# Scaling and shifting a projection operand: split by tile or split by columns

## What was changed

Before, a tile's 288 columns were scaled and shifted by one engine, in two instructions (256 prompt columns, 32 sample columns): ScalarE had tile 3 of layer 0 and tiles 1, 3 and 5 of layer 1, VectorE the other twelve. After, ScalarE scales and shifts the 256 prompt columns of all sixteen tiles and VectorE the 32 sample columns of all sixteen. The rounding of a tile waits for both.

```diff
 def shifted(k):
     act.wait_ge(sem("x_scaled"), KD * SHIFTED[l, which] + k + 1)
-    for g, t0, n in GRP:
-        a = hT[:, k * T + t0:k * T + t0 + n]
-        last = A(a, a, ACT.Identity, scale=gain[l][:, which, k, g:g + 1],
-                 bias=mods[l][:, 24 * which + k, g:g + 1])
-    last.then_inc(sem("shifted_by_scalar"), 1)
+    a = hT[:, k * T:k * T + GRP[0][2]]
+    A(a, a, ACT.Identity, scale=gain[l][:, which, k, 0:1], bias=mods[l][:, 24 * which + k, 0:1]
+      ).then_inc(sem("prompt_shifted"), 1)

 def rounded(k):
-    act.wait_ge(sem("shifted_by_scalar" if k in mine else "shifted_by_vector"),
-                shifted_before(l, which, k) + 1)
+    for kind in ("prompt_shifted", "sample_shifted"):
+        act.wait_ge(sem(kind), KD * SHIFTED[l, which] + k + 1)
     A(hi[:, k * T:(k + 1) * T], hT[:, k * T:(k + 1) * T], ACT.Copy).then_inc(sem("operand_hi"), 1)

 for k in range(KD + 1):
-    if k in mine:
+    if k < KD:
         shifted(k)
     if k == 6 and which == 0:
         round_weights((NP + KD) * l + 2)
     if k:
         rounded(k - 1)
...
 def shift(k):
     dve.wait_ge(sem("x_scaled"), before + k + 1)
-    for g, t0, n in GRP:
-        a = hT[:, k * T + t0:k * T + t0 + n]
-        last = v.tensor_scalar(a, a, gain[l][:, which, k, g:g + 1], mods[l][:, 24 * which + k, g:g + 1],
-                               ALU.mult, ALU.add)
-    last.then_inc(sem("shifted_by_vector"), 1)
+    g, t0, n = GRP[1]
+    a = hT[:, k * T + t0:k * T + t0 + n]
+    v.tensor_scalar(a, a, gain[l][:, which, k, g:g + 1], mods[l][:, 24 * which + k, g:g + 1],
+                    ALU.mult, ALU.add).then_inc(sem("sample_shifted"), 1)
...
-                    if k and k - 1 in mine:
+                    if 1 <= k <= KD:
                         shift(k - 1)
```

More of the change, by code:

```diff
@@ L145 @@
 TH = T + 2
[L148 to L159, removed]
 def ada_slabs(place):
@@ L1278, in round_tiles @@
             def round_tiles(l, which, hi):
-                mine = tiles_by_scalar(l, which)
                 act.wait_ge(sem("gain_ready"), NORMS[l, which] + 1)
@@ L1693, in modulate @@
                 r = RMS[l, name]
-                mine = [k for k in range(KD) if k not in tiles_by_scalar(l, which)]
                 def scale(k):
```

## The program it belongs to

```python
sh1, sc1, g1, sh2, sc2, g2 = [m[:, None, :] for m in jnp.split(mod, 6, axis=-1)]
h = _rms(x, p['norm1_w'][l]) * (1 + sc1) + sh1
...
proj = jnp.einsum('bld,dn->bln', h, p['w_in'][l])
```

## The kernel as it stood

| what | before |
|---|---|
| median of 3 runs | 1723.74 us (1720.69 to 1725.46) |
| profiled execution, its own time | 1720.09 us |
| span of the profiled execution | 1718.3 us |
| busy: TensorE / VectorE / ScalarE | 1662.6 / 1284.7 / 1045.1 us |
| share of TensorE in the chain that ended last | 89% |
| VectorE shift, L1706, ns min / median / max (half are 256 columns, half 32) | 290 / 350 / 413, 24 times |
| VectorE scale, L1699, 288 columns, median | 449 ns, 16 times |
| ScalarE rounding of a tile, L1296, 288 columns, median | 428 ns, 16 times |
| VectorE remainder of a tile, L1714, 288 columns, median | 449 ns, 16 times |
| ScalarE rounding of a weight tile, L1328, mean | 1055 ns, 58 times |

### Its profile

How to read it: one execution, slowest core, us unless ns; L and a number is a source line. 1 busy time by engine, 2 the same in 40 slices (tenths; PEclk the granted TensorE clock), 3 DMA queues, 4 the chain that set the end, 5 groups by cost and what they waited for, 6 DMA issues and landing times.

```text
span 1718.3 us, 26287 instructions
## 1 busy us (share of the span) xinstructions
PE 1662.6 (97%) x9487; PEld 1387.1 (81%) x9487; DVE 1284.7 (75%) x1484; ACT 1045.1 (61%) x1177; POOL 94.7 (6%) x58
## 2 busy tenths in 40 slices
PE   5999999999989999999999999999999999999997
PEld 3888579999978866978888888888888788788885
DVE  2676346666465745588898898898898998988996
ACT  2453335444345443566777777777777777777774
POOL 0000100000000010000010010010010010100100
PEclk9999999999999999999999999999999999999998
DMA  9772455445446323589999999999999999999993
GB/s 365 284 297 81 156 201 188 166 155 190 163 153 242 124 80 114 202 302 358 377 347 384 358 363 390 366 366 383 344 392 386 342 374 379 347 396 357 362 378 117
DMA packets 111403, 486.70 MB, mean 283 GB/s; under 512 B 9974, under 2 KB 10134, under 8 KB 98912
## 3 DMA queue, kind: packets, MB, share of 16 engines
q1 hardware_dynamic: 106128, 475.71, 74.4%
q0 software_dynamic: 5200, 9.97, 2.0%
HBM read 480.66 MB, written 12.53 MB: 287 GB/s over the span
## 4 chain that ended last, share of the span: by engine, by line
PE 89%; DVE 5%; ACT 2%; issue 2%; DMA 1%; SPq 0%; POOL 0%; DVEq 0%; ACTq 0%; POOLq 0%
PE bank L1171 17%; PE bank L1150 11%; PE bank L1152 11%; PE bank L1151 11%; PE bank L675 8%; PE bank L677 7%; PE bank L676 7%; PE bank L720 2%; PE bank L683 2%; DVE u_lo L2249 2%; PE bank L1160 1%; PE bank L849 1%; PE bank L912 1%; PE bank L690 1%; ACT u_hi L1558 1%
## 5 line engine op out<-in xcount | busy, mean ns | idle before, releaser
L2249 DVE TENSOR_TENSOR u_lo<-xring,u_hi 128x2048 fp32r<-128x2048 f32 x335 | 764.3, 2289 | 92.8 <-ACT u_hi L1558 88.0
L1558 ACT ACTIVATE u_hi<-xring 128x2048 fp32r<-128x2048 f32 x335 | 640.6, 1915 | 51.3 <-PE bank L1171 48.4
L1150 PE MATMUL bank<-u_hi,hg_hi 128*128 128x512 f32 x896 | 362.4, 404 | 4.8 <-DVE u_lo L2249 4.8
L1152 PE MATMUL bank<-u_hi,hg_lo 128*128 128x512 f32 x896 | 350.7, 391 | 0.0
L1151 PE MATMUL bank<-u_lo,hg_hi 128*128 128x512 f32 x896 | 349.8, 390 | 0.0
L1150 PEld LDWEIGHTS bank<-u_hi,hg_hi 128*128 128x128 f32 x896 | 168.2, 188 | 41.8 <-DVE u_lo L2249 7.8
L1152 PEld LDWEIGHTS bank<-u_hi,hg_lo 128*128 128x128 f32 x896 | 168.2, 188 | 36.2
L1151 PEld LDWEIGHTS bank<-u_lo,hg_hi 128*128 128x128 f32 x896 | 168.7, 188 | 31.2
L675 PE MATMUL bank<-hm_hi,wm_hi 128*128 128x288 f32 x464 | 143.5, 309 | 10.0 <-DVE hm_lo L1714 6.9
L1171 PE MATMUL bank<-u_hi,at_hi 128*128 128x512 f32 x444 | 137.4, 391 | 2.1 <-DVE at_lo L2332 2.1
L676 PE MATMUL bank<-hm_hi,wm_lo 128*128 128x288 f32 x464 | 138.3, 298 | 0.0
(11 more groups left out here) (350 smaller groups left out, 2411.2 us busy)
## 6 DMA issues: line engine op xcount, KB each, us to landing
xring<-w_moe SPq DMA_DIRECT2D x336, 1024.0 KB, 7.2
ring<-w_ada SPq DMA_DIRECT2D x32, 1536.0 KB, 6.8
ring<-w_win SPq DMA_DIRECT2D x22, 1024.0 KB, 7.4
ring<-w_up SPq DMA_DIRECT2D x22, 1024.0 KB, 4.8
ring<-w_down SPq DMA_DIRECT2D x8, 1408.0 KB, 6.1
ring<-w_wo SPq DMA_DIRECT2D x8, 1024.0 KB, 4.8
ring<-w_wqb SPq DMA_DIRECT2D x2, 1152.0 KB, 6.3
ring<-w_wkvb SPq DMA_DIRECT2D x2, 1024.0 KB, 5.7
```

What stands on the lines that cost most here:

```text
L1150: mm(banks[p % 2][:, :], hg_hi[:, k], w_hi, start=k == 0, stop=False)
L1152: last = mm(banks[p % 2][:, :], hg_lo[:, k], w_hi, start=False, stop=k == KD - 1)
L1558: A(u_hi[:, split_at(p, c)], xring[:, r * UNITW:(r + 1) * UNITW], ACT.Copy).then_inc(sem("u_hi_done"), counts)
L2249: v.tensor_tensor(u_lo[:, s], xring[:, r * UNITW:(r + 1) * UNITW], u_hi[:, s].bitcast(F32), ALU.subtract).then_inc(sem("u_lo_done"), counts)
```

## Forecast, written ahead of the run

TensorE, busy 97% of the span, waits for the projection operand, whose chain ScalarE now paces, and for a rounded weight in layer 1. Layer 0's +0.7 us and layer 1's +0.3 make +1 us of 1724: 1724.7 us, range 1720.5 to 1728.5.

## On the chip

The kernel needs nearly the same time, 0.2% more.

| | before | after |
|---|---|---|
| median of 15 runs each, compared side by side | 1720.58 us (1717.95 to 1725.46) | 1724.37 us (1718.76 to 1727.71) |
| ratio after / before, 95% interval | | 1.002 [1.0011, 1.0028] |
| profiled execution, its own time / its span | 1720.09 / 1718.3 us | 1723.99 / 1722.2 us |
| busy: TensorE / VectorE / ScalarE | 1662.6 / 1284.7 / 1045.1 us | 1666.5 / 1282.1 / 1048.4 us |

The kernel became slower by 0.2%, 3.8 us between the medians; the interval is 1.9 to 4.8 us of 1720.58.

A forecast was written before the change was run, and what follows sets the result against it.

The forecast's parts named there:

- Range and side: Whole kernel: 1724.7 us, range 1720.5 to 1728.5; within 0.3%: 0.90, faster by over 0.3%: 0.04, slower: 0.06.
- ScalarE as the pace of the operand: Input projections: ScalarE paces the chain at 0.87 us a tile, prompt part 0.53, rounding 0.34; layer 0's last remainder about 51.1.
- The early start lost to VectorE's later work: Layer 0: first product perhaps 0.7 us earlier, but VectorE's clearings and weight tile 3 make TensorE wait until about 57.5: +0.7 us.
- almost no slack: Layer 0, before the change: weight tile 3's remainder ended at 56.53 us and TensorE took it at 56.77.
- Layer 1: +0.3 us forecast: Layer 1 projections: same sum from 493.7 ends near 502.2 instead of 501.86; TensorE already waits 0.69 us there: +0.3 us.
- The rival, later weight tiles that each wait (1729 us): VectorE does not catch up; some six later weight tiles each wait like 0.69 us, about 4 us more; slower: 0.06.
- in all +1 us: Total over both layers' input projections: +0.7 us in layer 0 and +0.3 us in layer 1, of 1724 us.

## Review

### Why the prediction was right, and where its sum was short

The main cause of the measured 3.8 us (1720.58 to 1724.37 us, ratio 1.002 [1.0011, 1.0028]) is a small delay and time that TensorE then spends at half clock. The change delays TensorE by 0.7 us in the projections; the rest is time at half clock, which in the two profiled executions is lost 110 us later, in products that the change does not touch. By the mean granted clock of each run, 27 runs with a short delay lost 19.8 ± 0.8 us to the clock and 58 runs without it 17.5 ± 0.5, which is 2.3 us; together with the delay that is the 3.0 us between the mean times (1721.3 and 1724.3 us). Two experiments show that it is the delay and not the new split: the old kernel with an extra clearing that delays TensorE by 0.9 us took 1724.32 us against 1720.0 (ratio 1.002 [1.0008, 1.0031]), and the new kernel with part of a clearing moved off that path took 1720.0 us against 1720.0 (1.0001 [0.9989, 1.0013]). How the delay brings more half clock is not shown.

- **Range and side: right.** 1724.37 lies in 1720.5 to 1728.5, and the change stayed within 0.3%. That the figure lies so near the forecast 1724.7 is luck: the forecast was 1 us above the 1723.74 us of three runs, and in fifteen runs the kernel before took 1720.58. A base 3.2 us too high and a change 2.8 us too small nearly cancelled.
- **ScalarE as the pace of the operand: right.** A tile was put at 0.87 us and took 0.82 (0.49 for the prompt columns, 0.33 for the rounding); the last remainder of layer 0 was forecast for 51.1 us and ended at 50.89. The Trainium skill, "ScalarE: Activation LUTs", Rules for kernel authors, budgets about 0.3 us and 0.83 ns an element for an instruction with a bias pointer; by an estimate from it 256 columns take 0.51 us. The trace lies on either side of it: the instruction lasts 0.59 us, and 0.49 us pass from its start to the next one's.
- **The early start lost to VectorE's later work: right.** The first product began 0.63 us earlier (44.97 instead of 45.60 us), and TensorE then waited 1.78 us for the remainder of weight tile 3, which it took at 57.40 us instead of 56.77; forecast was about 57.5. That TensorE left "almost no slack" there came in part from the clock, which was at 0.50 between 47 and 50 us in the profiled execution before and at 1.00 in the one after.
- **Layer 1: +0.3 us forecast, 0.1 measured.** The sum took 0.87 us a tile where 0.82 was measured, 0.4 us over eight tiles. The wait of TensorE for weight tile 3 still grew from 0.69 to 1.15 us, because the products ahead of it also started earlier.
- **The rival, later weight tiles that each wait (1729 us): it did not happen.** Matched by its place in TensorE's order, a product lay 0.71 us later after the change from 66 to 160 us, and 0.80 us later from 509 to 617 us.
- **The step that failed: "in all +1 us".** The sum held only the delay itself, 0.7 us by the traces. It took for granted that everything behind keeps its length when it moves. In the two profiled executions the same four products of layer 1's attention take 1.03 us before and 1.91 after, at a granted clock of 1.00 and 0.58; near 665 us the clock fell again, and together this is +3.3 us (the lag of a product behind its place before grows from 0.80 to 4.09 us).
- **What is not settled.** Ahead of the earlier of these falls TensorE waits 1.92 us in both executions, and why full clock followed in one and half clock in the other, no row shows. With the wait filled by dummy products the fall behind it was gone, but in four profiled executions with the wait unfilled there was none either. The later fall is there in the three profiled executions with a short delay (after the change, with the bare delay, with the wait filled) and missing in the other three; yet with the bare delay 1.6 of the 4.3 us were lost elsewhere, between 160 and 230 us. So that the loss belongs to layer 1's attention is not shown, and how often each fall comes can't be read from one trace of a kernel.
- **Not a multiplier.** A delay of 3.7 us at the same place, by two more clearings in the old kernel, gave a ratio of 1.0021 [1.0005, 1.0036], hardly more than the 0.9 us delay: so the loss to the clock does not grow with the delay.

### What to carry to other kernels

A change that moves work between two engines is judged by the last wait that it feeds: here VectorE got rid of work, but the chain through ScalarE ended 0.6 us later, and a buffer clearing that nobody needed yet stood between it and TensorE. A difference of a few microseconds between two executions can come from the granted clock alone, here 3.3 us in layer 1's attention: compare the granted clock of the stretches before a reason is looked for in the changed lines, take many runs, and try the bare delay as an experiment of its own. Moving an early clearing behind the critical weight tile was enough to take the loss back (ratio 1.0001).

### What the runs showed of the hardware that was not expected

- Under an unchanged kernel the mean granted clock of a run lay between 0.986 and 0.993 (46 runs of the kernel before), and with it went the span: it was 1714.5 to 1717.0 us in the nine runs at 0.993 and 1721.1 to 1724.8 us in the ten at 0.986 and 0.987.
- A delay of 0.9 us by one added clearing cost 4.3 us in the median (3.0 ± 0.8 in the mean), and one of 3.7 us cost 4.7 us (3.9 ± 1.1).
- The clock fell about 2 us after the end of a wait of 1.92 us, while TensorE was already at work again (wait to 618.38 us, half clock from about 620.3), and in four other executions the same wait was followed by full clock.
